# First chunks of a hybrid decoder layer: two x buffers, and the next chunk's norm among the present chunk's projections

**Profile.** The page is one execution under the profiler, slowest core; times in us unless marked ns, Lnnn a source line. Parts: engine busy times, 40 slices in busy tenths (PEclk is TensorE's granted clock), DMA queues, the critical chain, the costliest instruction groups (busy, mean ns, idle before and its releaser), DMA issues.

```text
span 2450.6 us, 56127 instructions; the slowest of 8 cores (2411.3 to 2450.6 us)
## 1 busy us (share of the span) xinstructions
PE 2270.7 (93%) x19712; PEld 1073.5 (44%) x19712; DVE 1031.8 (42%) x1713; ACT 1681.4 (69%) x2003; POOL 455.1 (19%) x549
## 2 busy tenths in 40 slices
PE   5788989998989989999999999999999999999996
PEld 2343444444444444444444444444444444434442
DVE  3444545445353544424424423342432433454643
ACT  2146778787887787888778878887888887422311
POOL 0022111111101132123013101301301220231301
PEclk9899999999999998999999999999999999999998
DMA  6877787686849886767544553564455446253543
GB/s 146 158 165 179 194 178 166 162 190 152 207 118 200 196 193 159 189 148 204 183 155 128 185 187 112 156 217 126 144 166 186 122 145 218 91 195 134 170 148 106
DMA packets 272141, 403.11 MB, mean 164 GB/s; under 512 B 30176, under 2 KB 197600, under 8 KB 271744
## 3 DMA queue, kind: packets, MB, share of 16 engines
q1 hardware_dynamic: 238496, 315.18, 45.5%
q0 software_dynamic: 33376, 84.34, 15.9%
HBM read 356.02 MB, written 85.39 MB: 180 GB/s over the span
## 4 chain that ended last, share of the span: by engine, by line
PE 78%; DMA 7%; issue 4%; ACT 4%; SPq 3%; DVE 2%; POOL 1%; ACTq 0%; DVEq 0%; POOLq 0%
PE pbig L1194 78%; DMA s_xs<-xT 3%; SPq L1895 3%; ACT s_pt L1366 2%; DMA s_kq<-kq_s 2%; DMA s_m<-m 1%; DMA s_kr<-k_s 1%; ACT L1366 1%; ACT s_rstd L1366 1%; DVE s_hT L1172 1%; DVE s_x L1172 0%; DMA u_s<-s_ust 0%; DMA conv_s<-s_cvst 0%; POOL s_ssA L1171 0%; DVE s_tmp L1171 0%
## 5 line engine op out<-in xcount | busy, mean ns | idle before, releaser
L1366 ACT ACTIVATE s_pt<-pbig,s_tb 128x1024 bf16<-128x1024 f32 x1024 | 1085.6, 1111 | 214.4 <-PE pbig L1194 212.8
L1194 PE MATMUL pbig<-s_h,s_wr 128*128 128x512 bf16 x2816 | 678.8, 382 | 14.4 <-DVE s_sa L1172 7.4
L1194 PEld LDWEIGHTS pbig<-s_h,s_wr 128*128 128x128 bf16 x2816 | 250.6, 98 | 322.4 <-issue 80.2
L1194 PE MATMUL pbig<-s_qr,s_kr 64*128 64x512 bf16 x2048 | 323.3, 387 | 49.4 <-ACT s_pt L1366 45.9
L1194 PEld LDWEIGHTS pbig<-s_vr,s_pt 128*128 128x128 bf16 x8192 | 299.5, 99 | 141.3 <-issue 98.3
L1194 PE MATMUL pbig<-s_vr,s_pt 128*128 128x65 bf16 x8192 | 338.4, 196 | 5.4 <-DVE s_atok L1171 2.8
L1172 DVE SCALAR_TENSOR_TENSOR s_sa<-s_th,pbig 128x512 f32<-128x512 f32 x176 | 120.9, 687 | 379.6 <-ACT s_th L1366 379.3
L1171 POOL TENSOR_TENSOR s_ssA<-s_ssA,s_sqr 128x512 f32<-128x512 f32 x112 | 153.1, 1367 | 501.5 <-ACT s_sqr L1366 498.8
L1194 PE MATMUL pbig<-s_actA,s_wr 128*128 128x512 bf16 x1024 | 243.9, 379 | 0.0
L1366 ACT ACTIVATE s_th<-pbig 128x512 f32<-128x512 f32 (+1 forms) x212 | 125.9, 594 | 160.2 <-PE pbig L1194 157.2
L1194 PEld LDWEIGHTS pbig<-s_qr,s_kr 64*128 64x128 bf16 x2048 | 73.5, 94 | 272.2 <-issue 268.8
(11 more groups left out here) (134 smaller groups left out, 2170.3 us busy)
## 6 DMA issues: line engine op xcount, KB each, us to landing
s_wr<-wg_b SPq DMA_DIRECT2D x88, 512.0 KB, 4.3
s_wr<-wu_b SPq DMA_DIRECT2D x88, 512.0 KB, 5.3
s_wr<-wd_b SPq DMA_DIRECT2D x128, 352.0 KB, 3.5
s_vr<-v_s SPq DMA_DIRECT2D x224, 130.0 KB, 3.5
s_kr<-k_s SPq DMA_DIRECT2D x224, 128.0 KB, 3.9
s_xs<-xT POOLq DMA_DIRECT2D x48, 512.0 KB, 8.0
s_u<-u_s POOLq DMA_DIRECT2D x32, 540.0 KB, 12.7
s_x<-xT POOLq DMA_DIRECT2D x32, 512.0 KB, 7.0
```

What stands on the lines that cost most here:

```text
L1194: ins = eng.matmul(out, lhsT=lhsT, rhs=rhs, start=start, stop=stop, **kw)
L1366: eng.activation(out=out, in_=in_, func=func, **kw).then_inc(sems[u.sem], 1)
```

**Starting point.**

| what | value |
|---|---|
| time, median of 3 (lowest to highest) | 2475.11 us (2470.45 to 2478.62) |
| the profiled execution, its own time | 2452.12 us |
| its span on the slowest core (core 2) | 2450.6 us |
| spans of the eight cores | 2411.3 to 2450.6 us |
| TensorE (PE) busy | 2270.7 us, 93% |
| ScalarE (ACT) busy | 1681.4 us, 69% |
| VectorE (DVE) busy | 1031.8 us, 42% |
| GpSimd (POOL) busy | 455.1 us, 19% |
| chain that ended last, share of PE | 78% |
| PE busy tenths, first five of 40 slices (61 us each) | 5 7 8 8 9 |

**Computes.**

```python
for l in range(DEPTH):                                   # DEPTH = 1, D_MODEL = 1024, SEQ = 8192
    h = rmsnorm(x, g_mix_pre[l])
    proj = h @ w_in[l]
    a_val, a_gate, q, k, v, f_logit = jnp.split(proj, splits, axis=-1)   # 512 each, f_logit 8
    u = a_val * jax.nn.sigmoid(a_gate)
    u = causal_depthwise_conv(u, conv_w[l], conv_b[l])   # width 31
    conv_out = jax.nn.silu(layernorm(u, conv_ln_g[l], conv_ln_b[l]))
    log_f = jax.nn.log_sigmoid(f_logit + b_forget[l])
    attn_out = forgetting_attention(heads(q), heads(k), heads(v), log_f)   # causal, 8 heads x 64
    mix = jnp.concatenate([conv_out, attn_out], axis=-1) @ w_out[l]
    x = x + rmsnorm(mix, g_mix_post[l])
    h = rmsnorm(x, g_ffn_pre[l])
    y = (jax.nn.silu(h @ w_gate[l]) * (h @ w_up[l])) @ w_down[l]           # D_FF = 2816
    x = x + rmsnorm(y, g_ffn_post[l])
```

**Change tried.** Chunks 1 and 3 get a second x buffer, `xs2`, which lies over the home of the later tiles `u4` and `xh`. The x of chunk i + 2 is requested at the start of chunk i's projections, with the x of chunk 1 at the very start, and each waits for the `hs` of two chunks before. The squares of chunk i + 1 are put after the first key block of chunk i, its `nst` and `hs` after the first value block. The query weights are requested after `hs` of chunk 0 and the gate weights after that of chunk 1 (both: chunk 2). `xh`, now in memory that `xs2` used, waits for the `hs` of chunk 3. In the planner, the duration of a transfer comes from a table instead of its bytes over a rate, and the issuing costs are new.

```diff
-DMA_FIXED, DMA_RATE = 1.8, 190e3
+DMA_FIXED = 2.0
+DMA_US = {"wf": 0.2, "wk": 7.3, "wv": 7.3, "wq": 7.3, "wg": 14.0, "x0": 0.9, "x": 1.6, ...}
...
+def x_before(i):
+    return i - 2 if i < 5 else i - 1
...
-        self.add(q, id, {"sp": 0.1, "pool": 0.6}[q], after, **a)
+        self.add(q, id, {"sp": 0.34, "pool": 0.65}[q], after, **a)
...
-                bus = max(bus, t + cost) + u.nbytes / DMA_RATE
+                bus = max(bus, t + cost) + u.moving
...
     def x_piece(i, g, q="pool"):
-        P.dma(q, ("x", i, g), (q + "_xs", g), 262144, [("hs", i - 1, 2 * g), ("hs", i - 1, 2 * g + 1)])
+        b = x_before(i)
+        P.dma(q, ("x", i, g), (q + ("_xsb" if i in X_OTHER else "_xs"), g), 262144, [("hs", b, 2 * g), ("hs", b, 2 * g + 1)])
...
+        load_x(1)
         norm_sq(0)
         yield from norm_fin(0)
         flush("h")
-        load_x(1)
         P.dma("pool", ("ident",), "ident", 65536)
         yield from p_kv(0)
-        yield from norm_fin(1)
-        flush("h")
-        load_x(2)
...
         yield from p_kv(1)
-        yield from norm_fin(2)
+        yield from p_kv(2)
         flush("h")
-        load_x(3)
-        P.dma("pool", ("wq",), "wq", 1048576, [("hs", 2, 7)])
-        P.dma("pool", ("wg",), "wg", 2097152, [("hs", 2, 7)])
-        yield from p_kv(2)
-        yield from norm_fin(3, 4, 1)
-        flush("h")
-        P.dma("sp", ("xh",), "late", 524288, batch=3)
+        P.dma("sp", ("xh",), "late", 524288, [("hs", 3, k) for k in range(8)], batch=3)
...
@@ p_kv(i)
+        if i < 3:
+            load_x(i + 2)
+        if i == 0:
+            P.dma("pool", ("wq",), "wq", 1048576, [("hs", 0, 7)])
+        if i == 1:
+            P.dma("pool", ("wg",), "wg", 2097152, [("hs", 1, 7)])
...
+            if hp == 0 and i < 3:
+                norm_sq(i + 1)
...
-            if tb == 1 and (i < 3 or i == 4):
-                norm_sq(i + (2 if i == 4 else 1))
+            if tb == 0 and i < 3:
+                yield from norm_fin(i + 1, NCH, 1)
+            if tb == 1 and i == 4:
+                norm_sq(6)
...
+    xs2 = over("u4", "xs2", [128, 8, CH], F32)
```

More of the change, by code:

```diff
@@ L27 @@
 HALO = 32
+X_OTHER = (1, 3)
 UW = HALO + CH
@@ L43 @@
 PE_TAIL = 0.17
-DMA_FIXED, DMA_RATE = 1.8, 190e3
+DMA_FIXED = 2.0
+DMA_US = {"wf": 0.2, "wk": 7.3, "wv": 7.3, "wq": 7.3, "wg": 14.0, "x0": 0.9, "x": 1.6, "x1": 1.6, "vecs": 0.3, "tri": 0.3, "ident": 0.3, "xh": 3.8, "cwb": 0.3,
+          "uhst": 0.7, "stu": 0.5, "stcv": 0.5, "sta": 1.8, "cv": 1.8, "at": 1.8, "kr": 0.5, "vr": 0.5, "qr": 0.5, "kq": 0.5, "vd": 0.3, "stk": 1.1, "stkd": 0.9,
+          "stq": 0.9, "stv": 3.7, "stvd": 2.1, "u4": 3.0, "w": 1.5, "sty": 1.6, "sty1": 0.9, "wo": 3.8, "cvt": 1.8}
 TABLE = 1.28
@@ L64 @@
 }
+def x_before(i):
+    return i - 2 if i < 5 else i - 1
 class Unit:
-    __slots__ = ("eng", "id", "cost", "after", "a", "seq", "stream", "lead", "glue", "sig", "sem", "step", "batch", "func", "nbytes", "left", "users", "ready", "end", "group", "opens")
+    __slots__ = ("eng", "id", "cost", "after", "a", "seq", "stream", "lead", "glue", "sig", "sem", "step", "batch", "func", "nbytes", "moving", "left", "users", "ready", "end", "group", "opens")
     def __getattr__(self, name):
@@ L122, in dma @@
     def dma(self, q, id, sem, nbytes, after=(), batch=1, **a):
-        self.add(q, id, {"sp": 0.1, "pool": 0.6}[q], after, **a)
+        self.add(q, id, {"sp": 0.34, "pool": 0.65}[q], after, **a)
         u = self.by_id[id]
         u.sem, u.step, u.batch, u.nbytes = sem, 16, batch, nbytes
+        u.moving = DMA_US.get(id[0], 0.1) * (0.5 if a.get("half") else 1.0)
         return id
@@ L1105, in build_program @@
     xs = tile("xs", [128, 8, CH], F32)
+    XS = lambda i: xs2 if i in X_OTHER else xs
     hT = [tile(f"hT{i}", [128, 8, CH], BF16) for i in range(3)]
@@ L1390, in scalar @@
                     e.wait_ge(*on(*x))
-                act(u, sq[:, k, :], xs[:, k, :], AF.Square)
+                act(u, sq[:, k, :], XS(i)[:, k, :], AF.Square)
             elif kind in ("nln", "mln", "xln", "yln"):
@@ L1510, in vector @@
                     e.wait_ge(*on("gv", (i - 3) // 2, 3))
-                STT(eng, hT[i % 3][:, k, :], xs[:, k, :], V(V_GPRE + k), rstd[:], ALU.mult, ALU.mult).then_inc(s, 1)
+                STT(eng, hT[i % 3][:, k, :], XS(i)[:, k, :], V(V_GPRE + k), rstd[:], ALU.mult, ALU.mult).then_inc(s, 1)
             elif kind == "lg":
@@ L1841, in gpsimd @@
             elif kind == "wq":
-                e.wait_ge(*on("hs", 2, 7))
+                e.wait_ge(*on("hs", 0, 7))
                 eng.dma_start(out=winQ[:], in_=win_d[:, :, C_Q:C_K]).then_inc(s, 16)
             elif kind == "wg":
-                e.wait_ge(*on("hs", 2, 7))
+                e.wait_ge(*on("hs", 1, 7))
                 eng.dma_start(out=winG[:], in_=win_d[:, :, 0:C_Q]).then_inc(s, 16)
@@ L1851, in gpsimd @@
                 for k in (2 * g, 2 * g + 1):
-                    e.wait_ge(*on("hs", i - 1, k))
-                eng.dma_start(out=xs[:, 2 * g:2 * g + 2, :], in_=xT_d[i, :, 2 * g:2 * g + 2, :]).then_inc(s, 16)
+                    e.wait_ge(*on("hs", x_before(i), k))
+                eng.dma_start(out=XS(i)[:, 2 * g:2 * g + 2, :], in_=xT_d[i, :, 2 * g:2 * g + 2, :]).then_inc(s, 16)
             elif kind == "u4":
@@ L1907, in sync @@
                 for k in (2 * g, 2 * g + 1):
-                    e.wait_ge(*on("hs", i - 1, k))
-                move(u, xs[:, 2 * g:2 * g + 2, :], xT_d[i, :, 2 * g:2 * g + 2, :])
+                    e.wait_ge(*on("hs", x_before(i), k))
+                move(u, XS(i)[:, 2 * g:2 * g + 2, :], xT_d[i, :, 2 * g:2 * g + 2, :])
             elif kind == "vecs":
@@ L1920, in sync @@
             elif kind == "xh":
+                for k in range(8):
+                    e.wait_ge(*on("hs", 3, k))
                 move(u, xh[:], xh_d)
```

**Predicted.** TensorE was taken to bound the kernel, though it waits in the first 140 us. Passages 9 to 15 us, clock 3 and forget sums 3 sum to 15 to 21 us saved, giving 2458 us, 8 in 10 between 2443 and 2470.

**After the run.** The kernel now needs 1.2% less time.

| | before | after |
|---|---|---|
| time, median of 4 | 2473.31 us (2470.45 to 2478.62) | 2441.87 us (2439.3 to 2457.39) |
| ratio after / before | | 0.9884, 95% interval 0.9838 to 0.9929 |
| profiled execution, its own time | 2452.12 us | 2440.33 us |
| spans of the eight cores | 2411.3 to 2450.6 us | 2400.9 to 2438.8 us |
| PE busy on the slowest core | 2270.7 us, 93% | 2247.5 us, 92% |

A forecast was written before the change was run, and what follows sets the result against it.

The forecast's parts named there:

- the earlier norm: Passages between chunks: the chain of sums and hT pieces starts three value blocks earlier; three passages save 3 to 5 us each.
- The gap that stays open: Each passage between chunks: 5.5 to 6 us of the chain stay open, or 3.4 us if drains fall where VectorE idles.
- the 8.7 us of the gap before: Each passage: from the sums' end at 48.67 us to full key matmuls at 57.40, eight hT pieces are made.
- three drains of the values: VectorE in each passage: an estimated 0.75 us per drained block, so the chain grows from 8.7 to about 11 us.
- three value blocks: TensorE in each passage: thirty-two value matmuls take 7.07 us, so three blocks cover 5.3 us of the chain.
- 9 to 15 in sum: Three passages between chunks in the head: a saving of 3 to 5 us each.
- 3 for the clock: Matmuls behind each gap: a shorter gap gives back part of the clock, up to 1.7 us three times, say 3.
- the 15 to 21 predicted: Whole head: the sum of savings from the passages, the clock and the forget sums' wait.
- The forget sums: TensorE's 5.6 us wait for GpSimd may shrink as x of chunk 4 leaves GpSimd's queue; 3 us counted.
- The path from the head to the end: Behind the head TensorE bounds the kernel, so nearly all of the 15 to 21 us should reach the end.
- The prediction's rival: Attention and feed-forward: new transfer costs reorder work, 1% of 2,300 us costs 23 us; slower by over 0.3%, chance 0.06.

**Why the prediction was right about the direction and wrong about the cause.**

**The main cause.** The gain comes from the second x buffer, through which x of a chunk can be requested one chunk earlier. Put into the kernel before by itself, with norms, planner costs and weight requests as they were, it gave 22.4 us (ratio 0.9909, interval 0.9886 to 0.9933). Everything else of the change without it gave nothing that the interval shows (0.9991, 0.9977 to 1.0004). All five kernels with two buffers lie between 0.988 and 0.991, whatever else they have.

**The step that failed.** The prediction said: "Earlier loading of x by itself gives nothing, as TensorE never waits for x between these chunks; the second buffer only permits the earlier norm." Both halves fell. The buffer with its early requests gave 22.4 us by itself, where the whole change gave 28.7 (17.6 to 40.1). With x early and the norms back between the projections the ratio was 0.9888, as with the whole change (0.9884), so the earlier norm in the program is not what the buffer is for. With one buffer and all else as changed, the early norms too, the ratio was 0.9991. In that one-buffer kernel the keys of chunk 2 came 5.2 us earlier than before, of which the new planner costs alone have 2.6, and a wait of 7.3 us, which the new costs alone show too (7.5 us), took the lead back. Whether the early norm with one buffer would give something under the old costs was not run.

The mistake was one of reading: the list of PE's waits names only the last releaser, an hT piece or a forget sum. The chain of waits of the kernel before, followed back from the end of the first 140 us on core 2, has the x transfers on it with 30.6%, the largest share (42.8 us, of which 14.0 are the first load). These lines show it (start, us, what):

```profile
26.52 7.02 DMA s_xs<-xT
...
34.16 0.22 ACT s_lt L1366
...
55.34 7.42 DMA s_xs<-xT
...
81.39 14.35 DMA s_xs<-xT
95.78 0.04 issue
95.82 0.07 ACT s_sq L1366
```

Late x reached TensorE in two ways. The smaller one is ScalarE's list: squares that wait for x have forget steps behind them (the line of `s_lt` above), and on core 2 TensorE waited 1.4, 2.3 and 3.0 us for what follows from these steps, 6.7 us in all. The larger one is the order of TensorE's own list, which the planner makes by the times at which it expects inputs to be ready. The last squares of chunk 1 were done at 36.0 us in the kernel before:

```profile
34.28 1.75 ACT L1366 ACTIVATE s_sq<-s_xs 128x512 bf16<-128x512 f32 x3
```

but their sums stood behind all of chunk 0's keys and values and ran at 46.78 us, and only then came the reciprocal root and the hT pieces, with TensorE idle. With x requested a chunk earlier, the planner put these sums ahead of chunk 0's projections by itself, also where the program text has the norms between the projections, and TensorE's waits for hT pieces fell from 26.0 to 5.0 us. So the 42.8 us of transfers in the chain are a sign of where to look and not the price of late x.

In the kernel with one buffer and early norms ScalarE stood 18.64 us before a square, and a forget exponential of 0.21 us behind it cost TensorE 7.3 us. The Trainium skill states the rule of the queue, on its page "PSUM — Partial Sum Buffer", section "Engine vs sequencer instructions": the queues of ScalarE, VectorE and GpSimdE are strictly first in, first out. The trace agrees for ScalarE: a step of 0.21 us stood behind these 18.64 us.

**The gap that stays open.** The prediction left 5.5 to 6 us of gap in each passage: the 8.7 us of the gap before, plus three drains of the values, less three value blocks of TensorE. The passage to chunk 2 has a gap of that size (about 5.6 us on core 2), and the one to chunk 3 about 2.9 us (96.8 to 99.8) behind a wait of 3.8 us for a drain. The passage to chunk 1 has no gap, as the planner put chunk 1's sums ahead of chunk 0's projections, not behind a value block. That also shows in the clock: TensorE was busy throughout 40 to 70 us of the changed kernel and was granted 1.00, where the kernel before had 0.70 from 50 to 60 us. The windows of the kernel after, core 2 (stretch, us, busy us of PE, PEld, DVE, ACT, POOL, granted clock, DMA share, GB/s):

```profile
40.00:50.00 10.00, 10.00 (x47) 4.68 (x46) 7.64 (x15) 2.88 (x6) 0.58 (x1) 1.00 1.06 213
50.00:60.00 10.00, 10.00 (x79) 5.27 (x77) 4.63 (x15) 1.81 (x6) 1.47 (x6) 1.00 1.04 216
60.00:70.00 10.00, 10.00 (x49) 4.44 (x46) 6.16 (x11) 5.28 (x10) 0.00 (x0) 1.00 1.04 160
70.00:80.00 10.00, 6.17 (x48) 3.00 (x47) 6.45 (x14) 0.53 (x3) 0.00 (x0) 0.83 1.03 260
```

Over the eight cores the passages became shorter by 11.4, 5.5 and 9.4 us, 26.4 with unrounded values. The prediction had 9 to 15 in sum, and 3 for the clock.

**The cost that it did not see.** The first keys came 6.5 us later, in every kernel with two buffers (34.2 to 35.1 us) and in none with one (28.4 to 28.6). ScalarE's timeline of the kernel after, core 2, shows the first part of it:

```profile
18.45 1.15 ACT L1381 ACTIVATE s_sq<-s_xs 128x512 bf16<-128x512 f32 x2 [2.03 <-DMA s_xs<-xT]
20.48 0.69 ACT L1381 ACTIVATE s_rstd<-pbig,s_epsb 128x512 f32<-128x512 f32 x1 [0.88 <-PE pbig L1209]
24.59 0.63 ACT L1381 ACTIVATE s_sq<-s_xs 128x512 bf16<-128x512 f32 x1 [3.42 <-DMA s_xs<-xT]
25.12 0.61 ACT L1381 ACTIVATE s_rstd<-s_rstd 128x512 f32<-128x512 f32 x1
```

The x of chunk 0 was not delayed: its last squares ran at 18.45 us (18.76 before). But the planner had put a square of chunk 1 between the two halves of chunk 0's reciprocal root, and ScalarE waited 3.42 us for the x of chunk 1 before it went on with chunk 0. TensorE's list then had chunk 1's eight sum matmuls ahead of chunk 0's forget matmuls; these are the last two of the sums, and the forget matmuls behind them:

```profile
33.25 1.10 PE L1209 MATMUL pbig<-s_sq,s_ones_bf 128*128 128x512 bf16 x2 [1.86 <-ACT s_sq L1381]
34.15 1.55 PE L1209 MATMUL pbig<-s_wf,s_hT 128*128 128x8 bf16 x32
```

The hT pieces of chunk 0 were done at 31.3 us (27.8 before), and the keys started at 35.56 (28.59 before). So of 7.0 us on this core 3.5 come by the order of ScalarE's list and 3.5 by that of TensorE's.

**The sum.** 26.4 us from the passages, less 6.5 at the start, and 1.6 from chunk 3 make 21.5 us at the first query matmul, close to the 15 to 21 predicted. That is two errors which cancel, so luck and not a confirmation.

**The forget sums.** The prediction counted 3 us of their wait of 5.6, because x of chunk 4 leaves GpSimd's queue; 1.8 us came (5.6 to 3.8). The reason was wrong too. In the kernel before, core 2, GpSimd stood 13.11 us before a unit of the convolution weights (`s_cwb`) until a small constant (`s_m`, 16 KB) had landed, and the forget sums (`s_cs`) were behind that unit. The chain of the kernel before has it (start, us, what):

```profile
105.05 24.85 DMA s_m<-m
...
130.06 0.05 POOL s_cwb L1775
...
130.56 0.07 POOL s_cs L1788
```

In the changed kernel this unit and six of its followers (6.07 us) still stand ahead of the sums. With the new planner costs alone the sums come first, and TensorE does not wait for those of chunk 3 at all.

**The path from the head to the end.** The prediction said that what is won at the head reaches the end, as TensorE bounds the rest. The runs bear this out in the main, but not one for one. The table has the lead over the kernel before in us, at TensorE's first, third and fourth block of query matmuls (means over the cores of one profiled execution each; before: 141.6, 292.3 and 397.3 us), and what the ratio of the timed executions gives:

| kernel | first block | third | fourth | by the ratio |
|---|---|---|---|---|
| the whole change | 21.5 | 17.0 | 16.9 | 28.7 (17.6 to 40.1) |
| the same with the old planner costs | 25.2 | 28.6 | 29.8 | 26.7 (22.3 to 31.1) |
| the same with the norms between the projections | 24.2 | 23.6 | 24.3 | 27.4 (21.3 to 33.3) |
| the same with late weights | 29.9 | 25.1 | 24.0 | 25.6 (19.7 to 31.5) |
| the second buffer alone | 32.6 | 25.4 | 23.5 | 22.4 (16.5 to 28.0) |
| the new planner costs alone | 6.7 | 1.4 | 1.4 | 6.4 (1.0 to 11.5) |
| one buffer, all else as changed | 1.0 | 0.9 | 1.4 | 2.2 (-1.0 to 5.6) |

In four of the kernels 4.5 to 7.2 us of the first lead are gone by the third block. On core 2, just behind the first block, TensorE waited for staging tiles of VectorE (4.6 us with the buffer alone, 3.9 with late weights) and once for gate weights (1.3 us), and in the changed kernel for queries loaded back from memory (4.9 us). How much of the loss each wait makes was only read on one core, not shown by a run.

**The way to a slower kernel.** The prediction's rival was a worse order from the new transfer costs, with 23 us lost. The new costs alone gained 6.4 us (0.9974), and taking them out of the changed kernel changed nothing that can be measured (0.9891 against 0.9884).

**The predicted time.** 2458 us was predicted, with 2443 to 2470; 2441.87 was measured, 1.1 us below the range. The interval of the ratio (17.6 to 40.1 us) holds both the 21.5 us seen at the head and the 31 us between the medians, so whether the rest of the kernel added something is open for that one comparison; up to the fourth block of query matmuls it did not.

**What to carry to other kernels.**

When the engine that bounds a stage waits for a result, follow the chain past its direct releaser before calling a transfer harmless: a unit that waits for data blocks the short, urgent units behind it in the same engine's list. In this kernel, whose planner moves ready work forward, the place of the norm in the program text made no difference that could be measured, and the time at which its data was requested made 22 us, so a spare buffer is worth trying by itself first. Then look at what the planner moves forward too eagerly: here work of the next chunk stood ahead of the present one and cost 6.5 us at the start.

**What the runs showed of the hardware that was not expected.**

The early requests filled the DMA engines. Their share, which can come out above 1 as the profile counts it, was 1.03 to 1.18 in every 10 us stretch from 20 to 90 us of the changed kernel, where before it had fallen to 0.24 to 0.66 in every stretch from 30 to 80. The first store of values, 1040 KB, took 20.5 us to land in the changed kernel and 12.9 in the kernel before, where the share was 0.66 from 70 to 80 us and 1.19 from 80 to 90 us. In the changed kernel it ended up on the path. That the fuller engines are the reason was not shown: with the query and gate weights requested late it still took 18.4 us. The chain that ended last, kernel after, core 2, first 140 us (start, us, what):

```profile
72.92 20.48 DMA v_s<-s_vst
93.60 0.70 DVE s_vst L1186
94.43 2.42 PE pbig L1209 x8
```

The drain of chunk 2's values waits for the store of the pair of chunks before, and TensorE waits 3.8 us for the drain. What an earlier or faster landing of this store would give was not tried.
